# A feed-forward whose products take the high and low parts of the operand side by side

## The chip, the core and the metric

The kernel runs on one core of a Trainium2 chip. The metric is the device time of one execution in microseconds. All operands and results are fp32 in memory. The engines that matter are TensorE (PE; its weight loads are listed as PEld), VectorE (DVE), ScalarE (ACT), GpSimd (POOL) and SyncE (SP), which issues the transfers.

## What is computed

Two transformer blocks with one set of 256 tokens of width 2048. The change touches only the feed-forward of the first block:

```python
h = rmsnorm(x, g_pre_ffn[l]) * (1.0 + scale2) + shift2
gu = h @ w_ffn_in[l]                       # 2048 x (2 x 5632)
g_ffn, u_ffn = jnp.split(gu, 2, axis=-1)
y = (jax.nn.silu(g_ffn) * u_ffn) @ w_ffn_out[l]   # 5632 x 2048
x = x + gate2 * rmsnorm(y, g_post_ffn[l])
```

## The kernel before

**Split products.** To keep fp32 accuracy with TensorE's one-pass fp32r products, every operand is a sum of two fp32r parts, high and low. A product w x a is taken as wh x ah + wh x al + wl x ah; the fourth part is dropped. `pe_products` (L410) does this for one eighth of a unit: four weight tiles of 128x128, three products each (L418, L419, L420), twelve products with a weight load before each.

**The stream of weights.** The weights of all stages are one stream of units. A unit is 16 tiles of 128 rows by 256 columns (2 MB) and is brought in two halves into a ring of four (`wraw`). Each unit is split in eight eighths: ACT makes `wh` by a copy (L937, `act_split`), DVE makes `wl` by a subtraction (L1397, `dve_split`), both in a ring of four eighths. ACT may split eighth s when eighth s-4 is multiplied; `eighth_multiplied` counts that, and `low_made` tells TensorE that an eighth is ready. `act_unit` and `dve_unit` run eight such slots and call `beside(q)` after slot q. DVE also sums the modulation vector step by step in its slots (L1426), in the first two hidden stages in every seventh slot.

**The feed-forward** runs in three parts, so that the hidden state fits. A hidden unit g gives one tile of 128 hidden columns: 128 gate columns and 128 up columns, out of the operand `ah`, `al` (16 tiles of 256 tokens, with a pitch of 272 words = 1088 bytes). Parts 0 and 1 have 16 hidden units and then eight output units of 256 columns each over those 16 tiles (`hidden0`, `ffn_out0`, `hidden1`, `ffn_out1`); part 2 has 12 hidden units and then the last third of the output product (`hidden2`, `ffn_out2`): 48 eighths, in four blocks of 512 output columns by twelve tiles. The units write banks 0 and 1, then 2 and 3 of PSUM by turns.

At the end of a hidden unit ACT takes the silu of the gate out of PSUM (L1191), DVE multiplies it with the other half (L1768), makes the high part (L1770) and the low part (L1771) and signals `hidden_made`. The output stage waits once for all tiles of its part. Its results are copied (part 0, ACT, L1199) or added (part 1, DVE, L1787; last third, DVE, L1799, four tiles at a time) to `y1`. In the last third ACT squares the finished tiles (L954) and TensorE sums the squares with a matrix of ones (`pe_sum`, L406) after the third, the fourth and the last sixth of the stage; then the root (L959).

## Time and profile before

| what | value |
|---|---|
| median of three runs | 2842.24 us (2838.37 to 2848.30) |
| the profiled execution | 2844.8 us, of which its span is 2843.2 us |
| TensorE busy | 2607.2 us, 19895 products |
| DVE busy | 1737.3 us |
| ACT busy | 1294.4 us |
| transfers | 493.40 MB, 174 GB/s in the mean |

A view of the profile gives for each engine the time in which it works, for each line of the kernel its instructions and what they waited for, and for any stretch of the span the same with the granted clock of TensorE: 1.00 is 2.4 GHz, 0.50 is 1.2 GHz. Products are pipelined, so the length that is given for one is longer than its share of the stream; the distance from one start to the next is what it costs. A product of fp32 (not fp32r) data appears as two records.

### The profile page before, as it was taken

The page shows a single profiled execution, that of the slowest core. Times are in us where ns is not written, and L with a number is a line of the kernel's source. Part 1 is how long each engine was busy: PE and PEld are TensorE (multiplying, and loading weights), DVE is VectorE, ACT ScalarE, POOL GpSimd, SP SyncE. Part 2 cuts the span into 40 slices and gives each one's busy share as a digit, 9 for nine tenths or more (in the row PEclk, how much of TensorE's full clock was granted, in tenths as well). Part 3 has the DMA queues.
Part 4 walks back from the last instruction along what each step waited for, and adds up shares of the span by engine and source line. Part 5 has one row for each costly group of instructions (what it writes and reads, how often), then busy time and mean ns, then how long its engine had stood idle before and what let it go on. Part 6 is the DMA issues. An engine that isn't in the chain of part 4 may idle for free.

```text
span 2843.2 us, 46844 instructions
## 1 busy us (share of the span) xinstructions
PE 2607.2 (92%) x19895; PEld 2452.6 (86%) x19895; DVE 1737.3 (61%) x2765; ACT 1294.4 (46%) x2291; POOL 195.6 (7%) x223
## 2 busy tenths in 40 slices
PE   3399998999998999999999999999789899997887
PEld 3399998999988999999999979999449699995587
DVE  6886667777767654665555468865334556653254
ACT  2245556554544444444444454444334465443243
POOL 0011121200010000000000021000210200001101
PEclk8599999999999999999999989999869999997688
DMA  9985565679875875785566434455005245551032
GB/s 323 332 292 164 188 198 186 202 245 302 267 222 150 236 208 178 216 235 165 181 190 181 163 104 149 149 170 172 29 1 163 75 126 174 175 178 60 1 115 78
DMA packets 500398, 493.40 MB, mean 174 GB/s; under 512 B 14999, under 2 KB 468014, under 8 KB 499918
## 3 DMA queue, kind: packets, MB, share of 16 engines
q1 hardware_dynamic: 500190, 490.42, 55.4%
q8 instruction: 156, 2.56, 0.4%
q14 instruction: 52, 0.43, 0.0%
HBM read 488.28 MB, written 2.10 MB: 172 GB/s over the span
## 4 chain that ended last, share of the span: by engine, by line
PE 84%; DVE 8%; ACT 3%; DMA 2%; POOL 1%; issue 1%; SPq 0%; DVEq 0%; ACTq 0%
PE bank L418 24%; PE bank L420 24%; PE bank L419 24%; PE bank L887 2%; DVE acc L1426 2%; PE bank L806 1%; DMA araw<-in_w_ada_dram 1%; POOL X L2047 1%; PE bank L773 1%; DVE wl L1397 1%; DVE t L1749 1%; ACT wh L937 1%; PE bank L406 1%; PE bank L796 1%; PE bank L663 1%
## 5 line engine op out<-in xcount | busy, mean ns | idle before, releaser
L1397 DVE TENSOR_TENSOR wl<-wraw,wh 128x512 fp32r<-128x512 f32 x1464 | 1013.1, 699 | 851.1 <-ACT wh L937 847.6
L937 ACT ACTIVATE wh<-wraw 128x512 fp32r<-128x512 f32 x1464 | 914.7, 630 | 1189.9 <-PE bank L420 1104.6
L418 PE MATMUL bank<-ah,wh 128*128 128x256 f32 (+1 forms) x4896 | 1417.7, 290 | 37.3 <-issue 14.7
L420 PE MATMUL bank<-ah,wl 128*128 128x256 f32 (+1 forms) x4896 | 1402.4, 286 | 0.0
L419 PE MATMUL bank<-al,wh 128*128 128x256 f32 (+1 forms) x4896 | 1396.9, 285 | 0.0
L418 PEld LDWEIGHTS bank<-ah,wh 128*128 128x128 f32 x4896 | 933.5, 191 | 46.2 <-DVE al L1490 18.7
L419 PEld LDWEIGHTS bank<-al,wh 128*128 128x128 f32 x4896 | 930.7, 190 | 2.9 <-issue 1.4
L420 PEld LDWEIGHTS bank<-ah,wl 128*128 128x128 f32 x4896 | 931.9, 190 | 0.0
L1426 DVE SCALAR_TENSOR_TENSOR acc<-araw,vec,acc 128x1024 f32<-128x1024 f32 x180 | 238.2, 1324 | 9.6 <-DMA araw<-in_w_ada_dram 3.4
L418 PE MATMUL bank<-fh,wh 128*128 128x256 f32 x704 | 201.8, 287 | 7.7 <-DVE fl L1771 7.7
L419 PE MATMUL bank<-fl,wh 128*128 128x256 f32 x704 | 201.7, 286 | 0.0
L420 PE MATMUL bank<-fh,wl 128*128 128x256 f32 x704 | 200.6, 285 | 0.0
L2047 POOL TENSOR_TENSOR X<-X,t 128x256 f32<-128x256 f32 (+1 forms) x64 | 57.1, 913 | 1392.4 <-DVE t L1749 1392.4
L418 PEld LDWEIGHTS bank<-fh,wh 128*128 128x128 f32 x704 | 135.6, 193 | 8.3 <-DVE fl L1771 8.3
L420 PEld LDWEIGHTS bank<-fh,wl 128*128 128x128 f32 x704 | 135.8, 193 | 0.0
L419 PEld LDWEIGHTS bank<-fl,wh 128*128 128x128 f32 x704 | 134.8, 191 | 0.1
L398 PE MATMUL bank<-cs,acc 128*128 128x1 f32 x192 | 29.0, 281 | 62.1 <-DVE acc L1426 62.1
L406 PE MATMUL bank<-sq,cs 128*128 128x256 f32 (+1 forms) x160 | 62.9, 530 | 25.0 <-ACT sq L954 24.7
L398 PEld LDWEIGHTS bank<-cs,acc 128*128 128x128 f32 x192 | 28.9, 238 | 62.8 <-DVE acc L1426 62.8
L406 PEld LDWEIGHTS bank<-sq,cs 128*128 128x128 f32 x160 | 34.2, 246 | 52.1 <-ACT sq L954 49.8
L887 PE MATMUL bank<-sc,vv 128*128 128x272 f32 (+1 forms) x96 | 50.7, 683 | 8.8 <-issue 6.6
L887 PEld LDWEIGHTS bank<-sc,vv 128*128 128x128 f32 (+1 forms) x96 | 25.2, 300 | 33.2 <-issue 29.9
(309 smaller groups left out, 2093.4 us busy)
## 6 DMA issues: line engine op xcount, KB each, us to landing
araw<-in_w_ada_dram SPq DMA_DIRECT2D x192, 512.0 KB, 5.0
wraw<-in_w_ffn_in_dram SPq DMA_DIRECT2D x176, 512.0 KB, 5.4
wraw<-in_w_in_dram SPq DMA_DIRECT2D x74, 1024.0 KB, 5.5
wraw<-in_attn_w_in_dram SPq DMA_DIRECT2D x48, 1024.0 KB, 5.2
wraw<-in_gla_w_in_dram SPq DMA_DIRECT2D x48, 1024.0 KB, 5.4
wraw<-in_w_ffn_out_dram SPq DMA_DIRECT2D x44, 1024.0 KB, 5.3
wraw<-in_w_out_dram SPq DMA_DIRECT2D x16, 1024.0 KB, 6.9
wraw<-in_attn_w_out_dram SPq DMA_DIRECT2D x16, 1024.0 KB, 5.3
```

The source lines that it names most:

```text
L398: m = pe.e.matmul(k.b(7, 1, 8 * g + j), k.acc[:, g % 2, j * P:(j + 1) * P], k.C("ones", 0, 1), start=True, stop=True, skip_group_check=True)
L406: k.pe.e.matmul(k.b(6, n), k.C("ones"), k.sq[:, i % 4, 0:n], start=first, stop=last, skip_group_check=True).then_inc(k["squares_summed"], 1)
L418: pe.e.matmul(out(j), wh, ah(kt), start=first(j, i), stop=False, skip_group_check=True)
L419: pe.e.matmul(out(j), wh, al(kt), start=False, stop=False, skip_group_check=True)
L420: m = pe.e.matmul(out(j), wl, ah(kt), start=False, stop=last(j, i), skip_group_check=True)
L663: m = pe.e.matmul(k.b(6, n), k.C("ones"), k.sq[:, 2 * (c % 2) + j, 0:n], start=c == 0 and j == 0, stop=c == 7 and j == 1, skip_group_check ...
L773: pe.e.matmul(k.b(4 + n % 2, p=rows), lhs, proj[:, 16 + g, :], start=True, stop=True).then_inc(k["scores2_made"], 1)
L887: m = pe.e.matmul(k.b(4 + i), k.vv[0:n, j, i * P:(i + 1) * P], k.sc3[0:n, j, :], start=j == 0, stop=j == 2)
L937: act.e.activation(k.wh[:, s % RING, :], src, ACT.Copy).then_inc(k["high_made"], 1)
L1397: dve.e.tensor_tensor(k.wl[:, r, :], src, k.wh[:, r, :].bitcast(F32), ALU.subtract).then_inc(k["low_made"], 1)
L1426: m = dve.e.scalar_tensor_tensor(out=acc, in0=src, scalar=ccol, in1=acc, op0=ALU.mult, op1=ALU.add)
L2047: pool.e.tensor_tensor(k.X[:, kt, 0:n], k.X[:, kt, 0:n], k.t4[:, kt % 4, 0:n], ALU.add).then_inc(k["x_added"], 1)
```

## The change

The operand of the hidden stages and the hidden state are stored with the high and the low part of a tile next to each other (`pair`, `hidden`: tile, part, token). `wh` is multiplied with both parts in one product of 512 columns, which fills a bank: wh x high in its left half, wh x low in its right half. `wl` x high is added to the left half by a second product of 256 columns. So a weight tile has two products and two weight loads instead of three.

The two halves of a bank are added when it is read: in a hidden unit ACT copies the right halves of both banks to `t4` and DVE adds the left halves; ACT takes the silu one slot into the next unit and DVE forms the product after slot 3 of it. An output unit of part 0 is copied by ACT and added by DVE, one of part 1 takes two additions by DVE. The output stages wait for the tiles of the hidden state two by two, with each eighth. The last third has eight groups of 256 columns by six eighths instead of four blocks of 512 by twelve; two tiles are finished, squared and summed with each group, the sums one group later behind its fifth eighth.

```diff
...
+    def high(self, stage, kt, n):
+        return self.pair[:, kt, 0, :] if stage == 2 else self.ah[:, kt, 0:n]
+    def low(self, stage, kt, n):
+        return self.pair[:, kt, 1, :] if stage == 2 else self.al[:, kt, 0:n]
...
+        self.pair = sb("pair", [P, KT, 2, S], F32R, at=self.ah_at)
...
-        self.fh = sb("fh", [P, KT, S], F32R, at=big)
-        self.fl = sb("fl", [P, KT, S], F32R, at=big + 16384)
+        self.hidden = sb("hidden", [P, KT, 2, S], F32R, at=big)
...
-        def block(u):
-            return [[(rows4, columns(w_fo, 512 * (h // 3), 32 + 4 * (h % 3), 4, 512))] for h in (2 * u, 2 * u + 1)]
+        def third(u):
...
-        stage("ffn_out2", [block(u) for u in range(6)])
+        stage("ffn_out2", [third(u) for u in range(6)])
...
+def pe_wide(k, s, banks, pair, kts, first, last):
+    pe, r = k.pe, s % RING
+    pe.wait_ge(k["low_made"], s + 1)
+    for j in range(2):
+        for i, kt in enumerate(kts):
+            wh, wl = (x[:, r, i * 256 + j * P:i * 256 + (j + 1) * P] for x in (k.wh, k.wl))
+            pe.e.matmul(k.b(banks[j], 512), wh, flat(pair[:, kt, :, :]), start=first and i == 0, stop=last and i == 1,
+                        skip_group_check=True)
+            m = pe.e.matmul(k.b(banks[j], S), wl, pair[:, kt, 0, :], start=False, stop=last and i == 1,
+                            skip_group_check=True)
+    m.then_inc(k["eighth_multiplied"], 1)
+    if s in k.columns_at:
+        pe_ada(k, k.columns_at[s])
+    k.pe_beside.upto(s)
+def pe_wide_unit(k, u, banks, pair, sem, base):
+    for q in range(8):
+        k.pe.wait_ge(sem, base(q))
+        pe_wide(k, 8 * u + q, banks, pair, (2 * q, 2 * q + 1), q == 0, q == 7)
...
@@ -684,38 +725,39 @@
     for part in range(3):
         u0 = k.unit[f"hidden{part}"]
         for c in range(12 if part == 2 else 16):
-            g = 16 * part + c
+            g, b = 16 * part + c, 2 * (c % 2)
             if c >= 2:
                 pe.wait_ge(k["hidden_evicted"], g - 1)
             elif part:
                 pe.wait_ge(k["ffn_evicted"], 8 * part - 1 + c)
-            pe_unit(k, u0 + c, lambda j: k.b(2 * (c % 2) + j, S), S, stage=2)
+            pe_wide_unit(k, u0 + c, (b, b + 1), k.pair, k["operand_made"], lambda q: 16 + q + 1)
         if part == 2:
             break
         u0 = k.unit[f"ffn_out{part}"]
-        pe.wait_ge(k["hidden_made"], 16 * part + 16)
         for c in range(8):
+            b = 2 * (c % 2)
             if c >= 2:
                 pe.wait_ge(k["ffn_evicted"], 8 * part + c - 1)
-            pe_unit(k, u0 + c, lambda j: k.b(2 * (c % 2) + j, S), S, ah=k.fh, al=k.fl)
-    u0, sums = k.unit["ffn_out2"], 0
-    pe.wait_ge(k["hidden_made"], 44)
-    pe.wait_ge(k["root_made"], 3)
...
+            else:
+                pe.wait_ge(k["hidden_evicted"], 16 * part + 15 + c)
+            pe_wide_unit(k, u0 + c, (b, b + 1), k.hidden, k["hidden_made"], lambda q: 16 * part + 2 * q + 2)
+    u0 = k.unit["ffn_out2"]
+    def sums(c):
+        pe.wait_ge(k["root_made"], 3)
+        for i in (2 * c, 2 * c + 1):
+            pe_sum(k, 32 + i, S, i == 0, i == 15)
+    for e in range(48):
+        c, q = e // 6, e % 6
+        if q == 0:
+            pe.wait_ge(*((k["third_evicted"], c - 1) if c >= 2 else (k["hidden_evicted"], 43 + c)))
+        pe.wait_ge(k["hidden_made"], 32 + 2 * q + 2)
+        pe_wide(k, 8 * u0 + e, (2 * (c % 2), 2 * (c % 2) + 1), k.hidden, (2 * q, 2 * q + 1), q == 0, q == 5)
+        if q == 4 and c:
+            sums(c - 1)
+    sums(7)
...
@@ -1181,38 +1223,46 @@
 def act_feed_forward(k):
     act = k.act
+    def silu(g):
+        act.wait_ge(k["hidden_evicted"], g + 1)
+        gate = k.t4[:, 2 * (g % 2), 0:S]
+        act.e.activation(gate, gate, ACT.Silu).then_inc(k["silu_made"], 1)
     for part in range(3):
         u0 = k.unit[f"hidden{part}"]
         for c in range(12 if part == 2 else 16):
-            g = 16 * part + c
-            act_unit(k, u0 + c)
+            g, b = 16 * part + c, 2 * (c % 2)
+            act_unit(k, u0 + c, lambda q: silu(g - 1) if q == 1 and c else None)
             if g >= 2:
-                act.wait_ge(k["hidden_evicted"], g - 1)
-            act.e.activation(k.tmp[:, c % 2, 0:S], k.b(2 * (c % 2), S), ACT.Silu).then_inc(k["silu_made"], 1)
+                act.wait_ge(k["hidden_made"], g - 1)
+            act.e.activation(k.t4[:, b:b + 2, 0:S], k.bank[:, b:b + 2, S:512], ACT.Copy).then_inc(k["hidden_lower"], 1)
         if part == 2:
             break
         u0 = k.unit[f"ffn_out{part}"]
         for c in range(8):
-            act_unit(k, u0 + c)
+            act_unit(k, u0 + c, lambda q: silu(16 * part + 15) if q == 1 and not c else None)
             if part == 0:
                 b = 2 * (c % 2)
-                act.e.activation(k.y1[:, 2 * c:2 * c + 2, 0:S], k.bank[:, b:b + 2, 0:S],
-                                 ACT.Copy).then_inc(k["ffn_evicted"], 1)
-    u0, squared = k.unit["ffn_out2"], 0
...
-    for u in range(6):
-        act_unit(k, u0 + u)
-        squares(4 * (8 * u // 12))
-    squares(16)
+                act.e.activation(k.y1[:, 2 * c:2 * c + 2, 0:S], k.bank[:, b:b + 2, S:512],
+                                 ACT.Copy).then_inc(k["ffn_lower"], 1)
+    u0 = k.unit["ffn_out2"]
+    for e in range(48):
+        c, q = e // 6, e % 6
+        act_split(k, 8 * u0 + e + RING)
+        if e == 1:
+            silu(43)
+        if q == 2 and c:
+            act_squares(k, c - 1)
+    act_squares(k, 7)
     act.wait_ge(k["squares_summed"], 48)
     act_root(k, k.rs, S)
+def act_squares(k, c):
+    for i in (2 * c, 2 * c + 1):
+        k.act.wait_ge(k["third_evicted"], c + 1)
+        act_square(k, 32 + i, k.y1[:, i, 0:S])
...
+def dve_plus(k, dst, b, sem, value):
+    k.dve.wait_ge(sem, value)
+    return k.dve.e.tensor_tensor(dst, dst, k.bank[:, b:b + 2, 0:S], ALU.add)
 def dve_feed_forward(k):
     dve = k.dve
-    def hidden(g, c):
-        b = c % 2
+    def evict(g):
+        b = 2 * (g % 2)
+        dve_plus(k, k.t4[:, b:b + 2, 0:S], b, k["hidden_lower"], g + 1).then_inc(k["hidden_evicted"], 1)
+    def product(g):
+        b, c = 2 * (g % 2), g % 16
         dve.wait_ge(k["silu_made"], g + 1)
-        full = k.tmp2[:, b, 0:S]
-        dve.e.tensor_tensor(full, k.tmp[:, b, 0:S], k.b(2 * b + 1, S), ALU.mult).then_inc(k["hidden_evicted"], 1)
-        dve.wait_ge(k["hidden_evicted"], g + 1)
-        dve.after(dve.step(dve.e.tensor_copy(k.fh[:, c, :], full)))
-        dve.e.tensor_tensor(k.fl[:, c, :], full, k.fh[:, c, :].bitcast(F32), ALU.subtract).then_inc(k["hidden_made"], 1)
+        full = k.t4[:, b + 1, 0:S]
+        dve.after(dve.step(dve.e.tensor_tensor(full, k.t4[:, b, 0:S], full, ALU.mult)))
+        dve.after(dve.step(dve.e.tensor_copy(k.hidden[:, c, 0, :], full)))
+        dve.e.tensor_tensor(k.hidden[:, c, 1, :], full, k.hidden[:, c, 0, :].bitcast(F32),
+                            ALU.subtract).then_inc(k["hidden_made"], 1)
+    def both(dst, b):
+        dve.wait_ge(k["ffn_evicted"], 8)
+        dve.after(dve.step(dve.e.tensor_tensor(dst, dst, k.bank[:, b:b + 2, S:512], ALU.add)))
+        return dve.e.tensor_tensor(dst, dst, k.bank[:, b:b + 2, 0:S], ALU.add)
     for part in range(3):
         u0 = k.unit[f"hidden{part}"]
         for c in range(12 if part == 2 else 16):
-            dve_unit(k, u0 + c)
-            hidden(16 * part + c, c)
+            g = 16 * part + c
+            dve_unit(k, u0 + c, lambda q: product(g - 1) if q == 3 and c else None)
+            evict(g)
         if part == 2:
             break
         u0 = k.unit[f"ffn_out{part}"]
         for c in range(8):
-            dve_unit(k, u0 + c)
+            dve_unit(k, u0 + c, lambda q: product(16 * part + 15) if q == 3 and not c else None)
+            dst, b = k.y1[:, 2 * c:2 * c + 2, 0:S], 2 * (c % 2)
+            dve.wait_ge(k["eighth_multiplied"], 8 * (u0 + c + 1))
             if part:
-                dve.wait_ge(k["ffn_evicted"], 8)
-                dve.wait_ge(k["eighth_multiplied"], 8 * (u0 + c + 1))
-                dst = k.y1[:, 2 * c:2 * c + 2, 0:S]
-                dve.e.tensor_tensor(dst, dst, k.bank[:, 2 * (c % 2):2 * (c % 2) + 2, 0:S],
-                                    ALU.add).then_inc(k["ffn_evicted"], 1)
+                both(dst, b).then_inc(k["ffn_evicted"], 1)
+            else:
+                dve_plus(k, dst, b, k["ffn_lower"], c + 1).then_inc(k["ffn_evicted"], 1)
     dve_take(k, 80, 96, 12)
     u0 = k.unit["ffn_out2"]
-    for u in range(6):
-        dve_unit(k, u0 + u)
-        for blk in range(4):
-            if (12 * blk + 11) // 8 == u:
-                dve.wait_ge(k["eighth_multiplied"], 8 * u0 + 12 * (blk + 1))
-                dve.wait_ge(k["ffn_evicted"], 16)
-                for j in range(4):
-                    dst = k.y1[:, 4 * blk + j, 0:S]
-                    dve.e.tensor_tensor(dst, dst, k.b(2 * (blk % 2) + j // 2, S, (j % 2) * S),
-                                        ALU.add).then_inc(k["block_evicted"], 1)
+    for e in range(48):
+        c, q = e // 6, e % 6
+        dve_slot(k, 8 * u0 + e)
+        if e == 2:
+            product(43)
+        if q == 5:
+            dve.wait_ge(k["eighth_multiplied"], 8 * u0 + e + 1)
+            dve.wait_ge(k["ffn_evicted"], 16)
+            both(k.y1[:, 2 * c:2 * c + 2, 0:S], 2 * (c % 2)).then_inc(k["third_evicted"], 1)
     dve_scale(k, k.gate1, 80, 64, 3, 0.0)
```

## Rows read from the trace of the kernel before

**Rows 1.** The page: the span, and the engines' shares of the chain.

```profile
span 2843.2 us, 46844 instructions
PE 84%; DVE 8%; ACT 3%; DMA 2%; POOL 1%; issue 1%; SPq 0%; DVEq 0%; ACTq 0%
```

**Rows 2.** A stretch: length, busy PE, PEld, DVE, ACT, POOL, clock, DMA share, GB/s.

```profile
880.00:1055.00 175.00, 175.00 (x1469) 175.00 (x1469) 114.78 (x181) 81.53 (x137) 0.00 (x0) 0.99 0.80 226
```

**Rows 3.** Stretches, TensorE alone: length, busy (products), clock, DMA share, GB/s.

```profile
1150.00:1300.00 150.00, 150.00 (x1267) 1.00 0.79 222
1078.00:1138.00 60.00, 60.00 (x503) 1.00 0.58 185
2400.00:2560.00 160.00, 160.00 (x1273) 1.00 0.57 173
```

**Rows 4.** Timeline (start, length, instruction): a late load, second block, 272 columns.

```profile
1740.25 0.29 PE L420 MATMUL bank<-ah,wl 128*128 128x272 f32 x1
1740.37 0.19 PEld L418 LDWEIGHTS bank<-ah,wh 128*128 128x128 f32 x1
1740.38 0.38 PE L418 MATMUL bank<-ah,wh 128*128 128x272 f32 x1
```

**Rows 5.** Timeline: fp32 products, two records each, second block.

```profile
2260.04 0.62 PE L825 MATMUL bank<-ah,wlr 128*48 128x272 f32 x2
...
2260.95 0.62 PE L825 MATMUL bank<-ah,wlr 128*48 128x272 f32 x2
```

**Rows 6.** List of waits, 876 to 1658 us: total us, times, longest.

```profile
PEld bank L418 <- DVE fl L1771: 8.3, 3, 2.8
PE bank L406 <- ACT sq L954: 3.1, 3, 1.0
```

**Rows 7.** Timeline: the end of the first hidden stage.

```profile
1057.30 0.28 PE L420 MATMUL bank<-ah,wl 128*128 128x256 f32 x1
...
1058.89 0.41 DVE L1768 TENSOR_TENSOR tmp<-tmp,bank 128x256 f32<-128x256 f32 x1
...
1060.14 0.58 PE L418 MATMUL bank<-fh,wh 128*128 128x256 f32 x1 [2.56 <-DVE fl L1771]
```

**Rows 8.** Stretches, TensorE alone, at the lower clock behind the three stops.

```profile
1060.00:1063.40 3.40, 3.26 (x15) 0.50 0.98 294
1339.90:1346.70 6.80, 6.18 (x29) 0.50 0.51 154
1575.40:1578.80 3.40, 3.40 (x18) 0.50 0.81 296
```

**Rows 9.** Timeline: sums of squares in the last third, and its end.

```profile
1612.18 1.99 PE L406 MATMUL bank<-sq,cs 128*128 128x256 f32 x8 [1.02 <-ACT sq L954]
...
1652.32 2.96 ACT L954 ACTIVATE sq<-y 128x256 f32<-128x256 f32 x8
1655.29 1.28 ACT L959 ACT_TABLE_LOAD   x1
1656.59 0.47 ACT L959 ACTIVATE rs<-bank,cs 128x256 f32<-128x256 f32 x1
```

**Rows 10.** Groups by line, 876 to 1658 us: busy, mean ns, idle before.

```profile
L1397 DVE TENSOR_TENSOR wl<-wraw,wh 128x512 fp32r<-128x512 f32 x528 | 364.6, 691 | 323.6 <-ACT wh L937 323.0
L1426 DVE SCALAR_TENSOR_TENSOR acc<-araw,vec,acc 128x1024 f32<-128x1024 f32 x30 | 38.4, 1279 | 0.0
L1787 DVE TENSOR_TENSOR y<-y,bank 128x512 f32<-128x512 f32 x8 | 5.4, 680 | 0.0
L1199 ACT ACTIVATE y<-bank 128x512 f32<-128x512 f32 x8 | 4.7, 582 | 0.0
```

**Rows 11.** Timeline: the widest steady distance in the second hidden stage.

```profile
1157.39 0.29 PE L418 MATMUL bank<-ah,wh 128*128 128x256 f32 x1
...
1157.52 0.28 PE L419 MATMUL bank<-al,wh 128*128 128x256 f32 x1
```

More of the change, by code:

```diff
@@ L283, in stream @@
         rows8 = lambda r: r.rearrange("p (k n) -> p k n", n=256)
-        rows4 = lambda r: r.rearrange("p (k n) -> p k n", n=512)
         half = lambda w, c0, k0: [(rows8, columns(w, c0, k0, 8))]
@@ L291, in hidden @@
             return [[side(0, k0), side(1, k0)] for k0 in (0, 8)]
-        def block(u):
-            return [[(rows4, columns(w_fo, 512 * (h // 3), 32 + 4 * (h % 3), 4, 512))] for h in (2 * u, 2 * u + 1)]
+        def third(u):
+            halves = []
+            for p0 in (8 * u, 8 * u + 4):
+                copies, e = [], p0
+                while e < p0 + 4:
+                    c, q = e // 6, e % 6
+                    n = min(p0 + 4 - e, 6 - q)
+                    where = lambda r, at=(e - p0) * SUB, n=n: r[:, at:at + n * SUB].rearrange("p (k n) -> p k n", n=256)
+                    copies.append((where, columns(w_fo, 256 * c, 32 + 2 * q, 2 * n)))
+                    e += n
+                halves.append(copies)
+            return halves
         stage("w_in", [whole(w_in, c * 256) for c in W_IN_ORDER])
@@ L996, in act_operand @@
         if shift is None:
-            m = act.e.activation(k.ah[:, kt, 0:n], src, ACT.Copy)
+            m = act.e.activation(k.high(stage, kt, n), src, ACT.Copy)
         else:
-            m = act.e.activation(k.ah[:, kt, 0:n], src, ACT.Identity, bias=shift[:, kt:kt + 1])
+            m = act.e.activation(k.high(stage, kt, n), src, ACT.Identity, bias=shift[:, kt:kt + 1])
         m.then_inc(k["operand_high"], 1)
@@ L1489, in low @@
         dve.wait_ge(k["operand_high"], 16 * stage + kt + 1)
-        m = dve.e.scalar_tensor_tensor(out=k.al[:, kt, 0:n], in0=k.t4[:, kt % 4, 0:n], scalar=shift[:, kt:kt + 1],
-                                       in1=k.ah[:, kt, 0:n].bitcast(F32), op0=ALU.add, op1=ALU.subtract)
+        m = dve.e.scalar_tensor_tensor(out=k.low(stage, kt, n), in0=k.t4[:, kt % 4, 0:n], scalar=shift[:, kt:kt + 1],
+                                       in1=k.high(stage, kt, n).bitcast(F32), op0=ALU.add, op1=ALU.subtract)
         if kt % 2:
```

21 lines of the change are left out of this document (1 added, 20 removed).

## The prediction

> **What bounds the kernel now.** I read the page's head and its chain first: 84% of the 2843.2 us are TensorE work [rows 1], so the question is what one product costs and where TensorE stands still. Then the table by stretch: in the first hidden stage TensorE is busy for all 175.00 us, while DVE is busy for 114.78 and ACT for 81.53, and the transfers have a share of 0.80 without holding anybody up [rows 2]. The feed-forward (876 to 1657 us) is therefore paid by the product, except at the places that the list of waits names.
>
> The price of a product comes from counts over long steady stretches at the full clock [rows 3]. A count also takes in the two or three products that began before the stretch; without them the spacing is 150/1264.6 = 118.6 ns for 256 columns out of ah/al, 60/500.6 = 119.9 ns out of fh/fl, and 160/1270.7 = 125.9 ns for 272 columns (second half of the kernel). The reader should see two things: 256 columns at 2.4 GHz would be 106.7 ns, so there are some 12 ns on top; and 16 more columns cost 7.3 ns, which is 0.456 ns per column and not the 0.417 of the clock.
>
> **The change, part by part.** The feed-forward has 528 eighths (8 x 44 hidden units, 8 x 16 output units, 48 of the last third), each with four weight tiles: 2112 tiles. A tile was three products of 256 columns and three weight loads; it becomes one of 512, one of 256 and two loads. The columns stay 768 in number. What goes is one load and one start of a product.
>
> *The load.* Is it worth anything? In [rows 4] the load for the next product came late, 0.12 us after the product it should hide under had begun. That product had no load beside it for nearly all of its time, and yet the next one starts 0.13 us after it, the usual spacing. The late product then takes 0.38 instead of 0.29, since its weights come only now. So a load that lies under a product costs nothing, and the 12 ns belong to the stream of the product itself.
>
> *The start.* Are the 12 ns paid per product or per column? If per product, each tile saves 11.9 ns, 2112 x 11.9 = 25.1 us. If per column, the 512 columns take 118.6 + 256 x 0.456 = 235.3 ns, a tile 353.9 instead of 355.8, and the gain is 1.9 ns, 4.0 us. Two rows speak for the second. The slope between 256 and 272 columns leaves only 118.6 - 256 x 0.456 = 1.9 ns as a fixed part. And the fp32 products with 272 columns, which stream at half the rate, come every (2260.95 - 2260.04)/4 = 0.2275 us [rows 5], against 2 x 113.3 = 226.7 ns of pure columns: 1 ns of fixed part. I take the per-column price. There is one more unknown: out of ah/al, whose tiles lie 1088 bytes apart, a product takes 1.3 ns less than out of fh/fl with a pitch of 1024. The new operand has a pitch of 2048 bytes in both. If the hidden stages (1408 tiles) get the price of fh/fl, they lose 1408 x 3 x 1.3 = 5.5 us; I take half of it, 2.7. Tiles together: 4.0 - 2.7 = 1.3 us gained, with ends of 1.5 us lost and 25.1 us gained.
>
> *The idle at the three ends of the hidden stages.* TensorE waits for the last operand of the hidden state three times, 8.3 us together [rows 6]; [rows 7] shows one: last product at 1057.30, next at 1060.14, because the whole output stage waits for `hidden_made` 16. After the change each eighth waits only for its own two tiles. The last tile's silu is queued at ACT's slot 1 and its product at DVE's slot 3 of the following unit. An eighth is twelve products, 12 x 118.6 ns = 1.42 us. DVE's slot 3 opens when four eighths are multiplied (5.7 us in), behind ACT's and DVE's part of a split (about 1.4); the three operations of the product took 1.25 us from the start of the first (1058.89) to the next product of TensorE [rows 7], so the tile is there at 8.4 us. It is wanted at the eighth eighth, 10.0 us in. In the last third it is slot 2, 6.9 us, wanted at the sixth eighth, 7.1 us. So the 8.3 us go, and nothing takes their place. These margins, 1.6 us twice and 0.2 us once, are the cover; without it at most the 8.3 us would return.
>
> *The clock behind them.* Behind each of these stops the granted clock is 0.50 for a while: 3.26, 6.18 and 3.40 us of products at 1.2 GHz [rows 8], where one takes 213 ns. At the upper level this work takes 118.6/213 of the 12.84 us, so 5.7 us go with the stops. Without a stop I see no other fall inside the feed-forward. Bounds: 0 and 5.7.
>
> *The last third.* Sums of squares stop the stream twice, about 1.0 us of waiting each [rows 6], plus 1.99 us for the four sums [rows 9]: 6 us. In the new order 14 of the 16 sums stand in the stream, two eighths behind their squares, at 2 x 256/272 x 0.2275 = 0.43 us each: 6 us too. What is gained is the end: eight squares from 1652.32, then the table load and the root until 1657.06 [rows 9], 4.7 us, become two additions of 0.68, two squares of 0.37, the same table load and root with their hand-overs, some 3.7 us from the same point. Gain 1.0 us. The weights come in 16 transfers with 1 KB rows instead of 12 with 2 KB; the hidden stage shows that 1 KB halves keep up at a higher rate than this stage asks for [rows 2].
>
> *What is added.* Per hidden unit ACT gets a copy of 512 columns out of PSUM (like L1199, 0.58 us) and a silu out of SBUF in place of one out of PSUM; DVE an addition of 128x512 (like L1787, 0.68 us) [rows 10]. Each output unit of the first part gets an addition too, each of the second another one. DVE waits for ACT's copy at the end of every unit; queued behind it is the next weight split, and TensorE waits for that. The cover is the ring: when a unit ends, three eighths are already split, 3 x 1.42 = 4.3 us. At the worst slot DVE has a split (0.69), a step of the modulation (1.28) and the product (1.25) in a row, 3.2 us [rows 7, 10]; after that it catches up, since its load goes only from 66% to 114.78 + 15.3 x 0.68 = 125 of 175 us, 72%. I cost it at nothing. If the cover were gone, the whole addition would stand in the stream, 0.68 us in each of 44 hidden units, 30 us.
>
> **Sum.** 8.3 + 5.7 + 1.0 + 1.3 = 16.3 us. The profiled execution took 2844.8 us (span 2843.2), 2.6 above the median of the runs, 2842.24; so 2828.5 for such an execution and 2826 for a median.
>
> **The rivals.**
> A: the 12 ns are paid per product. For: 272 columns take 12.6 ns over their 113.3 and 256 take 11.9 over 106.7, not far from a constant. Against: the slope and [rows 5]. Gain 8.3 + 5.7 + 1.0 + 25.1 = 40.1, time 2802.
> B: the weight loads bound the stream, since they too are busy for 175.00 of 175.00 us [rows 2]. Then a 512-column product hides its load wholly and costs its columns, 213.3 ns, a tile 331.9, gain 23.9 x 2112 = 50.5 and 15.0 besides: 2777. Against: [rows 4], and that 272 columns, which hide a load better, pay as much. The Trainium skill, "Perfetto Trace Analysis", section "Identifying the Most-Contended Engine", says that the busy share of matmuls misleads and that of the weight loads is to be used; by it B would hold, and the trace does not agree.
> C, slower: a long stream runs worse than two short ones. The slowest steady spacing that I find is 0.13 us (1157.39 to 1157.52 [rows 11]), 0.51 ns per column; at that price a wide product takes 260 ns, a tile 378.6, 22.8 x 2112 = 48.2 lost against 15.0 gained: 2875. It decides from a wide product of 237.2 + 15.0/2.112 = 244.3 ns on. For it: spacings differ with the operand's place. Against: none of the means of [rows 3] is near.
> D: TensorE waits at the ends of the hidden units, since DVE stands behind ACT's copy. With the whole addition, 30 us, that is 2842.2 - 16.3 + 30 = 2856; from 0.37 us per unit on it eats the gain. Against: the ring's lead of 4.3 us.
>
> **How the numbers follow.** Forecast 0.59, A 0.25, B 0.03, C 0.04, D 0.09. A measurement of this kernel tells some 0.3% (8.5 us) from no change. Faster: the forecast nearly whole (0.57), A, B and a part of D (0.02): 0.87. Same: the rest of the forecast and a third of D, 0.05. Slower: C and the worse half of D, 0.08. The forecast by itself spans 2820 to 2834 (tiles between -1.5 and +4, the clock, the scatter of 3 us of a median). The range reaches down to A, 2799, and leaves out B, C and D.
>
> **What would show it.** The spacing from a 512-column product to the next: 235 to 238 ns right, 225 is A, 215 is B, above 244 is C. The waits at the three stage ends gone from the list and no 0.50 clock from 890 to 1640 us. DVE at some 72% in the first hidden stage, with no waiting of TensorE for `wl`. I am wrong if the wide product costs other than its columns, or if TensorE waits for a split behind an eviction.

## The result, and the profile after

The kernel after takes 2808.12 us (median of four runs, 2807.19 to 2813.72) against 2842.28 for before in the same set: ratio 0.9885, 95% interval 0.9868 to 0.9901. The forecast was 2826. The direction and the range held; the gain, 34 us, is more than twice the 16.3 that were worked out.

The page of after: span, the engines' busy time, and the shares of the chain, against [rows 1].

```profile
span 2807.7 us, 42757 instructions
PE 2575.6 (92%) x17783; PEld 2334.3 (83%) x17783; DVE 1777.6 (63%) x2825; ACT 1316.3 (47%) x2335; POOL 195.9 (7%) x223
PE 84%; DVE 9%; ACT 3%; DMA 2%; POOL 1%; issue 1%; SPq 0%; DVEq 0%; ACTq 0%
```

The chain is as before: TensorE sets the time. A stretch of the first hidden stage of after, all engines (columns as in [rows 2]):

```profile
880.00:1040.00 160.00, 160.00 (x911) 139.08 (x911) 113.89 (x180) 83.09 (x141) 0.00 (x0) 1.00 0.83 236
```

TensorE is busy throughout, the weight loads no longer are (139.08 of 160.00), and DVE has 71%, where 72 was forecast. Stretches of after, the 512-column product alone (length, busy, count, clock, DMA share, GB/s): the first hidden stage, the third, the first output stage.

```profile
890.00:1020.00 130.00, 130.00 (x369) 1.00 0.84 240
1420.00:1540.00 120.00, 120.00 (x348) 1.00 0.68 187
1060.00:1140.00 80.00, 80.00 (x230) 1.00 0.63 191
```

A weight tile has one such product, so these are prices of a tile: with the 1.1 products begun before a stretch taken off the count, 130/367.9 = 353.4 ns, 120/346.9 = 345.9 and 80/228.9 = 349.5 (one product more or less is 1 to 1.5 ns). From start to start over the whole stages they are 353.3 until a group of modulation products at 1031 us and 346.7 from there on in the hidden stages, and 350.0 in the output stages. Before, three times the spacing of [rows 3] was 355.8 in the hidden stages and 359.7 in the output stages (360.0 from start to start).

Durations of the stages, from the start of the last product of the stage before to that of the stage's own last product, in the two traces:

| stage | before, us | after, us | difference |
|---|---|---|---|
| hidden0 | 218.60 | 215.70 | -2.90 |
| ffn_out0 | 96.41 | 89.61 | -6.80 |
| hidden1 | 183.97 | 179.30 | -4.67 |
| ffn_out1 | 97.69 | 89.61 | -8.08 |
| hidden2 | 136.64 | 133.13 | -3.51 |
| ffn_out2 | 79.44 | 73.38 | -6.06 |
| attention of the second block with its output product | 235.71 | 230.03 | -5.68 |
| all else | 1794.7 | 1796.9 | +2.2 |

An output stage before was its 768 products of 120.0 ns, 92.16 us, and 4.25 or 5.53 of stop and slow clock. So the three output stages got 13.9 us from the stops (4.25, 5.53, and 4.14 in the last third) and 7.0 from their tiles (256, 256 and 192 tiles at 10.0 ns). The hidden stages got 4.7 and 3.5 from tiles, and hidden0 some 1.8 (440 tiles at 2.5 ns, and 72 behind the modulation products at 9.1). Its other 1.1 lie at its beginning, most of it at the lower clock: from 862 us on the granted clock is 0.50 (1.2 GHz) for 13.6 us before, and at the same place for 10.2 after. That part is not the change's, for the kernel with shifted pair (below), with the products of after, has 13.6 and the one with the waits alone, with the products of before, 10.2. Tiles 17.0, stops and the clock behind them 13.9: 30.9 us for the change.

The 5.7 us in the second block are not the change's. That stage as a whole, all products (columns as in [rows 3]; the granted clock is the third figure), in the kernel before:

```profile
1993.00:2229.00 236.00, 206.80 (x1117) 0.83 0.23 72
```

In the kernel after:

```profile
1963.00:2193.00 230.00, 200.93 (x1114) 0.86 0.24 74
```

In the kernel of the first experiment (below):

```profile
1990.00:2233.00 243.00, 215.64 (x1114) 0.79 0.23 70
```

The same work takes 230 to 243 us, longer where the granted clock is lower in the mean. One more set of runs of the kernel after (below) gave 2815.38, with the feed-forward unchanged and 238.69 us here.

### The profile page after: what moved, and what is told of

It reads as the page before. It is cut to its first block, busy times and chain, and to the rows that moved or that the text cites. A ratio compares the mean times of both kernels' runs of the same rounds, so it can differ in the third digit from the quotient of the medians.

```text
span 2807.7 us, 42757 instructions
## 1 busy us (share of the span) xinstructions
PE 2575.6 (92%) x17783; PEld 2334.3 (83%) x17783; DVE 1777.6 (63%) x2825; ACT 1316.3 (47%) x2335; POOL 195.9 (7%) x223
## 4 chain that ended last, share of the span: by engine, by line
PE 84%; DVE 9%; ACT 3%; DMA 2%; POOL 1%; issue 1%; SPq 0%; DVEq 0%; ACTq 0%
PE bank L451 17%; PE bank L434 16%; PE bank L436 15%; PE bank L435 15%; PE bank L453 9%; DVE acc L1476 2%; PE bank L929 2%; PE bank L848 1%; POOL X L2112 1%; DVE t L1799 1%; DMA araw<-in_w_ada_dram 1%; PE bank L815 1%; DVE wl L1447 1%; ACT wh L979 1%; PE bank L704 1%
## 5 line engine op out<-in xcount | busy, mean ns | idle before, releaser
L434 PE MATMUL bank<-ah,wh 128*128 128x272 f32 (+1 forms) x3488 | 1018.8, 292 | 28.4 <-issue 14.7
L436 PE MATMUL bank<-ah,wl 128*128 128x272 f32 (+1 forms) x3488 | 1004.7, 288 | 0.0
L435 PE MATMUL bank<-al,wh 128*128 128x272 f32 (+1 forms) x3488 | 999.9, 287 | 0.0
L434 PEld LDWEIGHTS bank<-ah,wh 128*128 128x128 f32 x3488 | 665.6, 191 | 36.8 <-issue 18.0
L435 PEld LDWEIGHTS bank<-al,wh 128*128 128x128 f32 x3488 | 664.5, 190 | 2.9 <-issue 1.4
L436 PEld LDWEIGHTS bank<-ah,wl 128*128 128x128 f32 x3488 | 664.7, 191 | 0.0
L451 PE MATMUL bank<-pair,wh 128*128 128x512 f32 x1408 | 495.2, 396 | 8.5 <-DVE pair L1540 4.9
L453 PE MATMUL bank<-pair,wl 128*128 128x256 f32 x1408 | 395.8, 281 | 0.0
L451 PEld LDWEIGHTS bank<-pair,wh 128*128 128x128 f32 x1408 | 265.7, 189 | 70.2 <-DVE pair L1540 9.2
L453 PEld LDWEIGHTS bank<-pair,wl 128*128 128x128 f32 x1408 | 267.8, 190 | 0.0
```

The lines of the kernel that those rows point to most:

```text
L434: pe.e.matmul(out(j), wh, ah(kt), start=first(j, i), stop=False, skip_group_check=True)
L435: pe.e.matmul(out(j), wh, al(kt), start=False, stop=False, skip_group_check=True)
L436: m = pe.e.matmul(out(j), wl, ah(kt), start=False, stop=last(j, i), skip_group_check=True)
L451: pe.e.matmul(k.b(banks[j], 512), wh, flat(pair[:, kt, :, :]), start=first and i == 0, stop=last and i == 1, skip_group_check=True)
L453: m = pe.e.matmul(k.b(banks[j], S), wl, pair[:, kt, 0, :], start=False, stop=last and i == 1, skip_group_check=True)
```

## The experiments

The quoted expectations call the kernels by numbers: e1 is the merging undone, e2 the waits alone, e3 both products with 512 columns, e4 the nudge, e5 half loads with three products, e6 the operand `pair` moved, e7 the hidden state moved by 32 bytes, e8 half loads with the merged products, e9 quarter loads with three products, e10 the hidden state moved by 160 bytes. Distances "from start to start" are between the starts of products in the trace.

**The merging undone.** Only the 512-column product is cut in two, each with its load; layout, waits and evictions stay.

```diff
-            pe.e.matmul(k.b(banks[j], 512), wh, flat(pair[:, kt, :, :]), start=first and i == 0, stop=last and i == 1,
+            pe.e.matmul(k.b(banks[j], S), wh, pair[:, kt, 0, :], start=first and i == 0, stop=False, skip_group_check=True)
+            pe.e.matmul(k.b(banks[j], S, S), wh, pair[:, kt, 1, :], start=False, stop=last and i == 1,
```

> The changed kernel, but its 512-column product is cut into two of 256 columns (high half, low half), each with its own load of the same weights: three products and three loads per tile as before, everything else (layout, evictions, waits) as after. If a product costs its columns and 1 to 3 ns, a tile is 2 to 3 ns dearer than after (346.7 ns in most stages) and the time 2808 + 2112 x 2.5 ns = 2813 us, with distances near 117. If each product with its load pays some 10 ns of its own, a tile is 356 to 358 and the time 2808 + 2112 x 10 ns = 2829 us. If the gain came from the layout alone, the time stays at 2808.

2838.91 us, ratio to before 0.9988 (0.9976 to 1.0001). The third product of a tile, hidden2 and ffn_out0:

```profile
1440.00:1560.00 120.00, 94.36 (x334) 1.00 0.67 183
1070.00:1150.00 80.00, 62.80 (x223) 1.00 0.59 181
```

With the 0.8 of them begun before the stretch taken off, 120/333.2 = 360.1 and 80/222.2 = 360.0 ns: 120.0 per product in every stage. With the new layout and evictions, but without the merging, the hidden products are therefore dearer than before (118.6): 5.9 us in 4224 of them, out of the 14 that the vanished stops give. In the trace the six stages of the feed-forward are 8.6 us shorter than before; the medians differ by 4.2 (2843.09 for before in this set; 0 to 7 by the interval). The profile is that of an execution of 2849.04 us, 10 above the median, with a second block of 243 us (above). From here to after the six stages get 23.4 us shorter, and the tiles account for 23 of them: 10.0 ns in 704 output tiles, 13.3 in 896 of the hidden stages, 6.7 in most of hidden0. That is what the merging is worth. (The medians of the two sets differ by 30.8; the rest lies outside the feed-forward.)

**The waits alone.** The kernel before, with the output stages waiting for two tiles at a time, and in the last third for one.

```diff
+        if made is not None:
+            k.pe.wait_ge(k["hidden_made"], made + 2 * q + 2)
...
-        pe.wait_ge(k["hidden_made"], 16 * part + 16)
...
-    pe.wait_ge(k["hidden_made"], 44)
...
+        pe.wait_ge(k["hidden_made"], 32 + kt + 1)
```

> The kernel before, with one thing of the change: the output stages wait for the hidden state two tiles at a time (one tile in the last third) and not once for all. Products, layout and evictions as before. The prediction's steps on the idle and the clock give 8.3 + 5.7 = 14 us, so 2842 - 14 = 2828 us, no 0.50 clock behind the three ends, and distances of 118.6 and 119.9 ns as before. If the stops were not worth that (idle that comes back at a later tile), the time stays above 2836.

2827.99 us, ratio 0.9949 (0.9935 to 0.9964): a gain of 15.1 us on the 2843.09 of before in this set (10 to 18 by the interval), against 8.3 + 5.7 = 14.0. In the trace the three stages behind the stops take 92.16, 92.16 and 75.10 us, together 14.1 less than before. TensorE in the first 10 us after each of the three stage ends:

```profile
1058.40:1068.40 10.00, 10.00 (x85) 1.00 0.53 157
1333.10:1343.10 10.00, 10.00 (x86) 1.00 0.51 157
1560.60:1570.60 10.00, 10.00 (x86) 1.00 0.49 153
```

No idle time and the full clock, where [rows 8] had 0.50. The first two terms of the sum are right by themselves. From start to start the products of hidden0 cost 118.6 ns, those of hidden1 117.5 until its modulation products pass and 118.6 behind them, those of hidden2 117.5, though nothing about them was changed: their price is not fixed by their form.

**Both products with 512 columns.** wl also passes over both parts, which adds the fourth product that the kernel drops.

```diff
-            m = pe.e.matmul(k.b(banks[j], S), wl, pair[:, kt, 0, :], start=False, stop=last and i == 1,
+            m = pe.e.matmul(k.b(banks[j], 512), wl, flat(pair[:, kt, :, :]), start=False, stop=last and i == 1,
```

> The changed kernel, but the product with the low weights takes 512 columns too (its low by low part is added, which the reference's accuracy doesn't need): two 512-column products per tile, 1024 columns. By columns alone at the price seen after (230 for 512, 117 for 256) a tile takes 460 ns and the feed-forward gets 2112 x 113 ns = 239 us longer, 3047 us. If a product paid 10 to 12 ns of its own and the clock's 213.3 ns, it would be 447 to 451 ns and 3020 to 3028 us.

3045.12 us. The first of the two products of a tile, hidden2 and ffn_out0:

```profile
1600.00:1740.00 140.00, 120.29 (x310) 1.00 0.54 149
1120.00:1220.00 100.00, 84.76 (x215) 1.00 0.48 145
```

From start to start a product takes 226.7 ns in the hidden stages and 233.3 in the output stages. (The rows give 140/309.1 = 452.9 and 100/214.1 = 467.1 for two.) I read this as 13.3 ns on top of 213.3 for each product with its load: 120.0 = 106.7 + 13.3, and 346.7 = 320 + 26.7. That reading fell later.

**A nudge.** Eight products of one column after two eighths of hidden0.

```diff
+    if s in (8 * k.unit["hidden0"] + 16, 8 * k.unit["hidden0"] + 64):
+        for n in range(8):
+            pe.e.matmul(k.b(7, 1, 200 + n), k.C("ident"), k.C("ones", 0, 1), start=True, stop=True, skip_group_check=True)
```

> The changed kernel with eight one-column products put into the first hidden stage behind its eighths 16 and 64. In the trace of after the first hidden stage ran at 353 ns per tile until one such group (the modulation's column sums) passed at 1031 us, and at 346.7 from there on, with the same code and addresses. If the price depends on a rhythm between products and loads that an interruption can change, the stage falls to 346.7 (or to a third value) after one of the two groups and the time is 2 to 3 us shorter; if it depends on the stage (its transfers, the modulation beside it), the distances stay at 236 and 117 until 1031 us.

2813.78 us. Hidden0 began at 346.7 ns per tile (883.7 to 898.2 us), where after, with the same code up to there, had begun at 353.3. The first nudge left it at 353.3, the second did not move it, and the modulation products at 1033 us brought it back to 346.7. So it was the other way round than expected. One code, one set of addresses, two prices: the stream has rhythms, and an interruption can change which one runs.

**Half the weight columns, three products.** As the first experiment, but 64 of a tile's 128 weight columns are loaded; half of the feed-forward's outputs are left out.

```diff
-            wh, wl = (x[:, r, i * 256 + j * P:i * 256 + (j + 1) * P] for x in (k.wh, k.wl))
+            wh, wl = (x[:, r, i * 256 + j * P:i * 256 + j * P + 64] for x in (k.wh, k.wl))
```

> Three products of 256 columns per tile as in e1 (120.0 ns each, that is 13.3 over the clock's 106.7), but each loads and multiplies only the first 64 of its 128 weight columns, so half of the feed-forward's outputs are left out. The number of products and the columns that stream are those of e1, the loads are half as long. If the 13.3 ns are the price of starting a product, the distance stays at 120. If they are what the load adds (it is as long as the stream and waits at its end), the distance falls to 107 to 110 and the time to about 2838 - 6336 x 11 ns = 2770 us.

2804.09 us. The third product of a tile, hidden2 and ffn_out0:

```profile
1415.00:1530.00 115.00, 93.52 (x339) 1.00 0.70 194
1055.00:1135.00 80.00, 63.56 (x229) 1.00 0.62 191
```

115/338.2 = 340.0 and 80/228.2 = 350.6 ns: 113.35 per product in the hidden stages where full loads took 120.0, and not the 107 to 110 expected. It looked as if the 13.3 ns followed the size of the load. The next runs say no. (The edit halves the load and, with it, the columns of weights that are multiplied; none of these runs parts the two.)

**Half the weight columns, the merged products.** The same edit in the kernel after; again half of the outputs are left out.

> The changed kernel (a wide and a narrow product per tile) with only the first 64 of the 128 weight columns loaded and multiplied, half of the feed-forward's outputs left out. If a load costs 13.3 ns per 128 weight columns on top of the columns that stream (as e1, e3 and e5 give for the hidden stages), a tile takes 320 + 2 x 6.7 = 333.3 ns in hidden1 and hidden2, where after took 346.7. If a product has a price of its own that doesn't hang on the load, it stays above 340. For the output stages half a load took off 3.3 ns in e5, so 343 to 347 after 350.

2799.43 us. The 512-column product, hidden0, hidden2 and ffn_out0:

```profile
900.00:1020.00 120.00, 120.00 (x354) 1.00 0.89 249
1410.00:1530.00 120.00, 120.00 (x354) 1.00 0.71 193
1050.00:1130.00 80.00, 80.00 (x229) 1.00 0.62 188
```

120/352.9 = 340.0 twice and 80/227.9 = 351.0. Not 333.3: in the hidden stages a tile with half loads costs 340.0 whether it has two products or three. In the output stages half loads take nothing off (351 after 350.0), where 343 to 347 was expected.

**A quarter of the weight columns, three products.** 32 columns; three quarters of the outputs are left out.

> Three products of 256 columns per tile as in e1 and e5, with only 32 of the 128 weight columns loaded and multiplied, three quarters of the feed-forward's outputs left out. By a price of the load that goes with its columns, the distance in the hidden stages is 106.7 + 3.3 = 110.0 ns (120.0 with whole loads, 113.35 with halves), in the output stages 106.7 + 6.7 + 1.7 = 115.0. If half loads had only passed a threshold below which a load is hidden, it stays at 113.3.

2812.70 us. The third product of a tile, hidden2 and ffn_out0:

```profile
1410.00:1530.00 120.00, 97.42 (x353) 1.00 0.71 194
1055.00:1135.00 80.00, 63.46 (x227) 1.00 0.62 188
```

120/352.2 = 340.7 and 80/226.2 = 353.7 (from start to start 340.0 and 352.5). Not 330 and 345: no tile is cheaper than 113.3 ns per 256 columns, whatever is loaded. Nor does a small load keep the stream there. Behind the modulation products of hidden0 and hidden1 the same tiles cost 353.4 from start to start; the third product in hidden0 from there on:

```profile
1025.00:1048.00 23.00, 18.30 (x66) 1.00 0.58 173
```

23/65.2 = 352.8, where one product more or less is 5 ns.

**A quarter of the weight columns, both products with 512.** Three quarters of the outputs are left out.

> As e3_both_wide (both products of a weight tile have 512 columns), but only the first 32 of a tile's 128 weight columns are loaded and used, so three quarters of the feed-forward's outputs are left out and the time of the whole is of no use; the price of a tile is read. Theory, after e8 and e9: the stream pays 6.67 ns for every 256 columns whatever is loaded, and a load adds between 0 and 6.67 ns. With full loads this kernel's tile took 453.3 ns in the hidden stages, which is 4 x 113.33 and so already the floor: with quarter loads it stays 453.3 there, and the output stages (466.7 with full loads) fall towards 453.3 but not under it. Rival: each product pays 13.3 ns for a full load, 6.7 for a half or a smaller one, whatever its length: then a tile is 2 x (213.3 + 6.7) = 440.0 ns. Second rival, the price follows the weight columns loaded: 2 x (213.3 + 3.3) = 433.3 ns.

3064.59 us. The first product of a tile, hidden2 and ffn_out0:

```profile
1600.00:1740.00 140.00, 118.28 (x303) 1.00 0.53 143
1120.00:1220.00 100.00, 84.71 (x215) 1.00 0.45 138
```

140/302.2 = 463.3 and 100/214.1 = 467.1 ns for a tile (from start to start 463.3 and 466.7). Both rivals (440 and 433) are far off, so a smaller load is not cheaper in itself. But 453.3 was expected in the hidden stages, and there it is 10 ns dearer with quarter loads than with full ones: which price a stream takes between its bounds was not predicted.

**Where the operand lies.** In the hidden stages pair is moved by 32 bytes; then the hidden state by 32, and by 160 bytes; the last two also have the last additions ahead of DVE's split.

```diff
-        self.pair = sb("pair", [P, KT, 2, S], F32R, at=self.ah_at)
+        self.pair = sb("pair", [P, KT, 2, S], F32R, at=self.ah_at + 32)
```

> The changed kernel with the operand of the hidden stages moved by 32 bytes, so that its tiles begin at 32 modulo 64, as those of the hidden state do. After took 346.7 ns per tile where tiles begin at 0 modulo 64 and 350.0 where they begin at 32. If the start address is the reason, the hidden stages go to 350.0 and the feed-forward gets up to 1408 x 3.3 ns = 4.6 us longer; if it is the stage, they stay at 346.7.

2819.37 us; from start to start 346.7 ns in all three hidden stages, 350.0 to 350.1 in the output stages, as in after.

```diff
-        self.hidden = sb("hidden", [P, KT, 2, S], F32R, at=big)
+        self.hidden = sb("hidden", [P, KT, 2, S], F32R, at=big + 32)
...
-        dve_slot(k, 8 * u0 + e)
+        if e < 47:
+            dve_slot(k, 8 * u0 + e)
...
+    dve_slot(k, 8 * u0 + 47)
```

> The changed kernel with the hidden state moved by 32 bytes, so that its tiles begin at 0 modulo 64, and with the last two additions of the last third put ahead of the weight split of their slot. If the address sets the price, the output stages go from 350.0 to 346.7 ns per tile: 704 x 3.3 ns = 2.3 us. The end of the feed-forward (last product to root) gets shorter by the split and its wait, 1.3 us. Together 2804.5 where after has 2808. If the stage is the reason, 2807.

2816.05 us, ratio 0.9912 (0.9897 to 0.9927). The output stages stay at 351; the hidden ones, whose operand had not moved, are at 346.7, 353.3, 346.7 and 353.3 in turn.

> The changed kernel with the hidden state moved by 160 bytes, so that its tiles begin at 128 modulo 256, as the operand's and the weights' tiles do, and with the last two additions ahead of the weight split as in e7. If the offset between the operand and the weights makes the rhythm of the output stages (0 bytes apart: 346.7 ns per tile; 96 or 128 apart: 350 to 351), they go to 346.7 and the time is 2.3 us less than e7's, with the end 1.3 us shorter than after's. If something else in the stage makes it, 350 stays.

2812.64 us, ratio 0.9912 (0.9887 to 0.9937). The 512-column product in ffn_out0 and ffn_out1:

```profile
1055.00:1135.00 80.00, 80.00 (x227) 1.00 0.62 188
1330.00:1410.00 80.00, 80.00 (x232) 1.00 0.63 188
```

80/225.9 = 354.1 and 80/230.9 = 346.5: the two prices of the hidden stages (353.3 and 346.7 from start to start) in place of 350. From start to start each output stage goes on with the price at which the hidden stage before it ended, and the price changes only at the two groups of modulation products. So, as far as one profile tells, the offset has to do with which rhythms there are and not with which one runs. The start modulo 64 bytes is not the reason.

**After, once more.**

> The changed kernel once more, for comparison on the same chip: 2808 us, 346.7 and 350.0 ns per tile, the first hidden stage in either rhythm. The attention of the second block, where nothing is changed, took 235.7 us with the output product behind it in the profile of before, 230.0 in that of after, 243 in those of e1 and e2; if it is no part of the change's effect, it takes any of these values here.

2815.38 us (2807.21 to 2820.63), ratio 0.9903 (0.988 to 0.9926), each of the six stages within 0.03 us of after's.

**All of it together.** Price of a weight tile in ns, from start to start over undisturbed parts of the stages, the last third included:

| kernel | products, weight columns | hidden stages | output stages |
|---|---|---|---|
| before | 3 x 256, 128 | 355.8 | 360.0 |
| waits alone | 3 x 256, 128 | 352.5 to 355.8 | 360.0 |
| merging undone | 3 x 256, 128 | 360.0 | 360.0 |
| half loads | 3 x 256, 64 | 340.0 to 340.8 | 350.0 to 355.0 |
| quarter loads | 3 x 256, 32 | 340.0 to 353.4 | 352.5 |
| after | 512 + 256, 128 | 346.7 to 353.3 | 350.0 |
| hidden state moved by 160 | 512 + 256, 128 | 346.7 to 353.3 | 346.7 to 353.3 |
| half loads | 512 + 256, 64 | 340.0 to 340.8 | 351.1 to 352.9 |
| both wide | 2 x 512, 128 | 453.3 | 466.7 |
| both wide, quarter loads | 2 x 512, 32 | 463.3 | 466.7 |

Every price lies between 113.33 ns for each 256 columns (340.0, 453.3) and that plus 6.67 ns for each product (360.0, 353.3, 466.7), to within 0.7 ns, and both ends are reached. On this reading 6.67 ns of the 12 on top of the columns belong to the columns, and 0 to 6.67 to the product with its load, by the rhythm. The 272-column products of [rows 3] fit too (125.9 ns, between 120.4 and 127.1). But the reading was put together after these runs, and the one price that was forecast from it alone (453.3 in the last kernel) came out inside the bounds and not at that value. Why a stream settles where it does stays open; so does whether the second part is the load's or the product's start, since here each product has its load.

## Why the prediction was wrong

**The tiles: the term that failed, 1.3 us against 17.0.** Three steps led there.

*The load under a product.* [Rows 4] shows a product that had no load beside it and was followed after the usual 0.13 us. That the spacing stays proves only that 10 ns can't be read off one product whose usual spacings lie between 0.11 and 0.13. Nor was the late load free: the next product in that timeline is

```profile
1740.60 0.28 PE L419 MATMUL bank<-al,wh 128*128 128x272 f32 x1
```

so the product that had to wait for its weights was followed after 0.22 us. Taking away one product with its load is worth 6.7 to 13.3 ns per tile (the first experiment against after), and halving the loads under three products takes 20 ns off a tile in the hidden stages (360.0 to 340.0). What goes with a third product and its load was put at nothing and is not.

*The slope.* 7.3 ns for 16 columns were carried on to 256 more. The price of one and the same product ranges from 117.5 to 120.0 ns with the rhythm, so the slope between 256 and 272 columns has an error of the size of the answer. The wide kernels give 113.33/256 = 0.443 ns per column instead of 0.456, with up to 6.67 fixed instead of 1.9. The scatter was in [rows 3], 118.6 and 119.9 for the same form; it was put down to the pitch. The fp32 rows had another load, of 48 columns [rows 5], and decide nothing.

*The layout.* The half loss of 2.7 us was too small for three products (120.0 in all hidden stages with the pair's pitch and the new evictions, 1.4 ns in 4224 products, 5.9 us). For the merged products no run prices it, since they come with the pair alone.

The spacing from a 512-column product to the next was to be 235 to 238 ns if the step was right and 225 if rival A was. It is 230 to 232 in the hidden stages from 1032 us on, 231.5 in the output stages and 236.7 in most of hidden0. That first stage, with 353.3 ns per tile, looks like the forecast's 353.9, but by luck: the same product costs 230 in the next hidden stage, and the kernel of the nudge began this very stage at 346.7 ns per tile. In the tiles' term A's 25.1 us came nearer to the 17.0 than the forecast's 1.3, and so did its time, 2802; from the gain without the second block's scatter, near 30 (below), A's 40.1 is 10 off and the forecast's 16.3 is 14 off. By the reading above its price per product holds for about half of the overhead, and the other half goes with the columns.

**Rival B** gave 2777. The weight loads were busy all the time in [rows 2] and are not after, but a wide product costs 226.7 ns and more, never its 213.3 of columns. Halving the loads takes 10 to 20 ns off a tile of three products (360.0 to 350.1 and 340.0), but a second halving nothing (352.5 and 340.0), and two wide products cost 466.7 in the output stages with 128 weight columns and with 32. The Trainium skill, "Perfetto Trace Analysis", section "Identifying the Most-Contended Engine", takes the loads' busy share, beside the share of the peak rate, as the measure of how close TensorE is to its limit. The loads' busy share does not carry over as a measure of this stream: it fell from 175.00 of 175.00 us to 139.08 of 160.00, while the tile there went only from 355.8 to 353.3 ns. Another page of the Trainium skill, "TensorE: Matmul & The Clock Gate", section "Back-to-back issue gap", gives about 131 ns for a product of 512 columns in a sustained stream of loads and products, and 215.8 ns as an estimate by its formula for an isolated one (512/2.4 + 2.5). The trace agrees with neither: no wide product here comes below 226.7 in the mean of a stage.

**The stops and the clock behind them: right.** 14.0 forecast, 13.9 in the stages, 14.1 in those of the kernel with the waits alone. The waits of TensorE in after from 870 to 1630 us:

```profile
PEld bank L451 <- DVE pair L1540: 4.0, 1, 4.0
PE bank L451 <- DVE wl L1447: 3.7, 1, 3.7
PEld bank L422 <- ACT sq L996: 3.5, 1, 3.5
PE bank L422 <- ACT sq L996: 3.2, 1, 3.2
```

The first two stand at the entry to the feed-forward, the last two at its end; the three stops of [rows 6] are gone. So is the lower clock; TensorE after the end of hidden0, where [rows 8] had 0.50 (behind the other two ends it is 1.00 as well):

```profile
1055.80:1065.80 10.00, 10.00 (x59) 1.00 0.54 167
```

The last tile of hidden0, whose unit ended with the product at 1055.79:

```profile
1062.99 0.42 DVE L1828 TENSOR_TENSOR t<-t 128x256 f32<-128x256 f32 x1
1063.44 0.29 DVE L1829 CAST hidden<-t 128x256 fp32r<-128x256 f32 x1
1063.77 0.43 DVE L1830 TENSOR_TENSOR hidden<-t,hidden 128x256 fp32r<-128x256 f32 x1
```

It is there at 1064.20, 8.4 us in, as forecast; the eighth eighth wants it after seven of 1.40, at 1065.7. In the last third the last product of hidden2 starts at 1547.44, and the tile is there 7.0 us later (6.9 forecast):

```profile
1554.05 0.42 DVE L1830 TENSOR_TENSOR hidden<-t,hidden 128x256 fp32r<-128x256 f32 x1
1554.53 0.19 PEld L451 LDWEIGHTS bank<-hidden,wh 128*128 128x128 f32 x1
```

Here the margin of 0.2 was used up. The first load of the sixth eighth starts 0.05 us behind the product before it (1554.48) instead of with it, and two tiles take 384 and 388 ns instead of 351: some 0.07 us, too short for the list above, which has no wait there.

**The cover held.** Groups of after, 870 to 1630 us: DVE's additions, ACT's copies and its silu.

```profile
L1814 DVE TENSOR_TENSOR t<-t,bank 128x512 f32<-128x512 f32 x44 | 29.9, 680 | 0.0
L1239 ACT ACTIVATE t<-bank 128x512 f32<-128x512 f32 x44 | 25.6, 581 | 0.0
L1230 ACT ACTIVATE t<-t 128x256 f32<-128x256 f32 x44 | 17.7, 402 | 0.0
```

The first two have the prices of [rows 10], and none of it reaches TensorE: hidden2 lasts 133.13 us, which is 384 tiles at 346.7 ns and nothing else. Rivals C and D have no trace; C's wide product of more than 244.3 ns is not seen.

**The end of the last third: 1.0 forecast, 0.1 got.** From the last product's start to the reciprocal it was 5.70 us and is 5.63. In the kernel before:

```profile
1651.46 0.28 PE L420 MATMUL bank<-fh,wl 128*128 128x256 f32 x1
1657.16 1.75 DVE L1448 RECIPROCAL rs<-rs 128x256 f32<-128x256 f32 x1 [2.62 <-ACT rs L959]
```

TensorE, DVE and ACT at the end of after:

```profile
1620.82 0.28 PE L453 MATMUL bank<-hidden,wl 128*128 128x256 f32 x1
1621.80 0.69 DVE L1447 TENSOR_TENSOR wl<-wraw,wh 128x512 fp32r<-128x512 f32 x1 [1.57 <-ACT wh L979]
1622.41 0.68 DVE L1835 TENSOR_TENSOR y<-y,bank 128x512 f32<-128x512 f32 x1
1623.12 0.69 DVE L1836 TENSOR_TENSOR y<-y,bank 128x512 f32<-128x512 f32 x1
1623.84 0.72 ACT L996 ACTIVATE sq<-y 128x256 f32<-128x256 f32 x2 [2.08 <-DVE y L1836]
1624.58 1.28 ACT L1001 ACT_TABLE_LOAD   x1
1626.45 1.75 DVE L1498 RECIPROCAL rs<-rs 128x256 f32<-128x256 f32 x1 [2.56 <-ACT rs L1001]
```

The two additions were counted, the split that stands ahead of them on DVE was not. With the additions first (hidden state moved by 32, above):

```profile
1622.87 0.28 PE L453 MATMUL bank<-hidden,wl 128*128 128x256 f32 x1
1623.19 0.69 DVE L1835 TENSOR_TENSOR y<-y,bank 128x512 f32<-128x512 f32 x1 [0.91 <-PE bank L453]
1623.91 0.69 DVE L1836 TENSOR_TENSOR y<-y,bank 128x512 f32<-128x512 f32 x1
1624.63 0.72 ACT L996 ACTIVATE sq<-y 128x256 f32<-128x256 f32 x2 [0.81 <-DVE y L1836]
1627.24 1.75 DVE L1498 RECIPROCAL rs<-rs 128x256 f32<-128x256 f32 x1 [1.96 <-ACT rs L1001]
```

4.37 us: 1.3 less. It shows in the trace and is too small to show in the times.

**What no step could hold.** The 5.7 us of the second block lie in the first comparison of before and after, and the sum knew of no such scatter. Without them the gain is near 30.

## What to carry to other kernels

The price of a product in a dense stream is to be taken as a range, here 113.3 to 120.0 ns for 256 columns, as soon as the same form shows two spacings in one trace; a slope over few columns inside that scatter says nothing. Merging two products that share their weights is worth about one product's part of the overhead, here 6.7 to 13.3 ns per tile. A wait for a whole stage's operand is worth its idle time and the slow clock behind it, and here that part came out within a few tenths of a microsecond of what the waits and the granted clock gave.

## What was not expected of the hardware

A stream of equal products runs at one of several prices (346.7, 350.0, 353.3 ns per tile in after) and an interruption of some products can move it from one to another. Loading a quarter of the weight columns does not make a product cheaper than 113.3 ns per 256 columns, did not keep it there (353.4 ns per tile instead of 340.0 behind the modulation products), and once made the stream dearer (463.3 against 453.3). The attention of the second block takes 230 to 243 us from run to run with the granted clock, a spread of 13 us beside a gain of 30.
